# A sharded encoder block: eight x buffers, weight loads queued behind x pieces, rope tables by slice, two query projections while x loads

## The chip, the cores and the metric

One Trainium2 chip, 8 cores, one program on all of them. Each core takes one batch element and computes the output of one half of its 2048 tokens (1024 tokens); keys and values are computed for all 2048. The metric is the device time of the slowest core in microseconds. The profile is that of the slowest core, core 2.

## The reference, cut to what matters

```
h    = rms_norm(x, norm_gain)                       # x: (4, 2048, 2048) float32
proj = h @ w_in                                     # 2048 -> 11776 columns
qa, ka, va, ga, qb, kb, vb, gb, za, zb = split(proj)
qa, ka = axial_rotary(rms_norm(qa)), axial_rotary(rms_norm(ka))
ya = softmax_attention(qa, ka, va) * silu(ga)       # mixer A: 8 query heads, 2 kv heads, dense
qb, kb = partial_rotary(qb), partial_rotary(kb)
yb = mix of 3 dilated windows(qb, kb, vb) * silu(gb)  # mixer B: 12 heads in 3 groups
merged = sigmoid(za + b0) * (ya @ w_branch_a) + sigmoid(zb + b1) * (yb @ w_branch_b)
out = rms_norm(x + merged @ w_out, final_gain)
```

## The kernel before

Everything is kept transposed: features on the 128 partitions, tokens along the free axis. `hT` is the normalised input, 16 chunks of 128 features by 2048 tokens in bfloat16. Tokens come in four slices of 512; **s** is the slice. The input x comes as 16 pieces `xt[g]` of 1 MB, g = 4s + q: piece g holds feature chunks 4q to 4q+3 of slice s, 8 KB for each partition.

The head of the kernel is what the change touches. It is written as generators ("streams") that yield small groups of instructions. A planner (`Streams.run`) keeps its own clock for each engine and for the DMA, with fixed costs for each kind of instruction, and at each step emits the group whose planned start less a bonus is earliest. The result is one fixed instruction list for each engine, run in that order on the chip: an engine whose next instruction waits for a semaphore holds everything behind it. The same holds for the two queues that issue DMAs, SP (x, tables, gains) and POOL (weights, with a cast from float32 to bfloat16). A group that only sets a flag is emitted together with the instructions of the same yield.

The streams of the head:

- `head_sums`: for each x piece a Square on ScalarE into one of two scratch areas (weight slots 6 and 7), and four matmuls with a matrix of ones that add the squares up in one PSUM bank for each slice. 64 matmuls in all. The matrix of ones is a part of the constant table `cbf`, which comes by DMA.
- `head_scale`: for each slice Ln and Exp on ScalarE give 1/rms; then 16 `scalar_tensor_tensor` on VectorE scale x into `hT` (four for each piece). After the fourth of piece g its buffer is free and `xload(g+5)` is issued on SP: there are 5 buffers.
- `kv_proj`: for each slice 32 matmuls of 512 columns for the two key heads ("k0" to "k3" below), each four behind the scaling of its piece, then 64 matmuls of 256 columns for the values ("v0" to "v3"). The keys go through `rope_post` (Square, one matmul, Ln, Exp, then five VectorE operations), which holds a PSUM bank of pool `pj` until its first VectorE operation.
- `projA`: query and gate projections of mixer A, 32 matmuls of 512 columns for each of q(h) and g(h), in the order q0, g0, q1, g1 and so on. q0 and g0 may start when 8 pieces are scaled; the rest waits for `kv_done`.

Pool `pj` has five PSUM banks; the projections leave one of them free for the small matmul of `rope_post`. Attention of mixer A (`attA_S`, `attA_PV`) needs `kv_done` for its output banks; it then runs interleaved with the remaining projections. At the start, SP issues x pieces 0 to 4, three small tables and the two rope tables of 1 MB each; POOL issues `cbf` and then the first weights, each behind the landing of an x piece (lines 500 to 511):

```
for g in (1, 2, 3, 3):
    w_issue(xbk[g])
```

Of the kernel before, what the change touches and what calls it, by code (L numbers as in the profile page):

```python
# [7 lines left out]
F32 = mybir.dt.float32  # L8
# [314 lines left out]
def build_nc(debug=False, stop_after=None):  # L323
# [24 lines left out]
    with es:  # L348
# [19 lines left out]
        stat = sb("s_stat", [128, 64], F32)  # L368
        pb = [es.enter_context(nc.psum_tensor("pb%d" % i, [128, 512], F32)) for i in range(8)]
# [3 lines left out]
        ones_bf = cbf[:, 128:256]  # L373
# [107 lines left out]
        rope_all = ["ropeC", "ropeS"]  # L481
# [8 lines left out]
        xbs += [g4(gain[:]), g4(af(10752, 12800))]  # L490
        xbk += [["gain"], ["xb4"]]
        NXB = len(xbs)
# [4 lines left out]
        def xload(g):  # L497
            S.dma("sp", xbs[g % NXB], xt_d[g].rearrange("p (k n) -> p k n", k=4), "x%d" % (g % NXB), writes=xbk[g % NXB])

        S.dma("sp", gnt[:], gn_d, "c_gnt", writes=["gnt"])  # L500
        S.dma("pool", cbf[:], cbf_d, "c_cbf", writes=["cbf"])
        MEMSET(eps_t[:], EPS, ["eps"])
        MEMSET(one_t[:], 1.0, ["one"])
        for g in range(NXB):
            xload(g)
        for g in (1, 2, 3, 3):
            w_issue(xbk[g])
        S.dma("sp", qkg[:], qkg_d, "c_qkg", writes=["qkg"])
        S.dma("sp", mb[:], mb_d, "c_mb", writes=["mb"])
        for s_ in range(2):  # L510
            S.dma("sp", rope[:, s_, :], ropeA_d[s_], "c_rope%d" % s_, writes=[rope_all[s_]])
# [13 lines left out]
        def head_sums():  # L525
            for s in range(4):
                bank = yield from X.alloc("S")
                for q in range(4):
                    g = 4 * s + q
                    yield from ge("xl", g + 1 - NXB)  # L530
                    ACT(sqs[g % 2], xbs[g % NXB], AF.Square, xbk[g % NXB], [("w", 6 + g % 2)])
                    yield
                    for j in range(4):
                        MM(pb[bank][:], ones_bf, sqs[g % 2][:, j, :], (q == 0 and j == 0), (q == 3 and j == 3),
                           [("w", 6 + g % 2), "cbf"], [PS(bank)], inc=(j == 3))
                    yield
                X.setf(("ss", s), bank + 1)
            X.setf("sums_done")

        def head_scale():  # L540
            rs_ = rsx[:]
            for s in range(4):
                yield from X.until(lambda: ("ss", s) in X.flags)
                bank = X.flags[("ss", s)] - 1
                ACT(rs_, pb[bank][:], AF.Ln, [PS(bank), "eps"], ["rs0"], scale=1.0 / D, bias=eps_t[:, 0:1])
                X.free("S", bank)
                yield
                ACT(rs_, rs_, AF.Exp, ["rs0"], ["rs0"], scale=-0.5)
                yield
                for q in range(4):  # L550
                    g = 4 * s + q
                    for j in range(4):
                        k = 4 * q + j
                        STT(hT[:, k, s * 512:(s + 1) * 512], xbs[g % NXB][:, j, :], gnt[:, k:k + 1], rs_,
                            xbk[g % NXB] + ["rs0", "gnt"], [("hT", k, s)])
# [23 lines left out]
        def rope_post(bank, t0, gc, dst, dkey, gate, done):  # L579
# [4 lines left out]
            MM(pb[b2][:], ones_bf, sqv[i], True, True, [("sq", i), "cbf"], [PS(b2)])  # L584
# [14 lines left out]
            TT(t1, qn, rope[:, 0, t0:t0 + 512], ALU.mult, ["qn", "ropeC"], ["t1"])  # L599
            yield  # L600
            yield from X.alloc("t2")
            TT(t2[0:64], qn[64:128], rope[64:128, 1, t0:t0 + 512], ALU.mult, ["qn", "ropeS"], ["t2a"])
            yield
            TT(t2[64:128], qn[0:64], rope[0:64, 1, t0:t0 + 512], ALU.mult, ["qn", "ropeS"], ["t2b"])
# [12 lines left out]
        def kv_proj():  # L617
            wkv = [W(tag, 0) for tag in (("ka", 0), ("ka", 1), ("va", 0), ("va", 1))]
            assert [w_[1][1] for w_ in wkv] == [0, 1, 2, 3]
            for s in range(4):  # L620
# [11 lines left out]
                for kvh in range(2):  # L632
                    fork(rope_post(kb[kvh], t0, 1, kaTs[kvh][:, t0:t0 + 512], ("kaT", kvh, s), always,
                                   partial(X.setf, ("k", kvh, s))), 0.3, "kpost")
                vb = []
                for i in range(2):
                    vb.append((yield from X.alloc("pj", 1)))
                for i in range(2):
# [16 lines left out]
                    fork(v_ev(), 0.3, "v_ev")  # L655
            X.setf("kv_done")
# [46 lines left out]
        def projA():  # L703
            yield from ge("sc", 8)
            for h in range(8):
                if h == 1:
                    yield from ge("sums_done", 1)
                    yield from ge("kv_done", 1)
                w = getw(("qa", h), 1 if h == 0 else 7)
                for sl in range(2):  # L710
                    b = yield from X.alloc("pj", 1)
                    yield from mm16(w, sl * 512, 512, b, 0.25)
                    fork(rope_post(b, sl * 512, 0, qaTs[h % 2][:, sl * 512:(sl + 1) * 512], ("qaT", h % 2, sl),
                                   lambda h=h: X.get("S_done") >= h - 1, partial(q_done, h, sl)), 0.3, "qpost")
                    yield
                w = getw(("ga", h), 0 if h == 0 else 7)
                for sl in range(2):
                    b = yield from X.alloc("pj", 1)
                    yield from mm16(w, sl * 512, 512, b, 0.25)
                    fork(silu_post(b, sgas[h % 2][:, sl * 512:(sl + 1) * 512], ("sga", h % 2, sl),  # L720
                                   lambda h=h: X.get("E_done") >= 2 * (h - 1), partial(X.setf, ("sg", h, sl))), 0.1, "silu")
# [9 lines left out]
        def attA_S():  # L731
            yield from ge("sc", 15)
# [24 lines left out]
            yield  # L757

        def attA_PV():
            yield from ge("Oready", 1)  # L760
            for h in range(8):
                vtok = vatoks[h // 4]
                for qb in range(2):
                    for kc in range(16):
# [5 lines left out]
                        MM(pb[7][:], ones_bf, pbufs[p], (kc == 0), (kc == 15), ["cbf", ("pbuf", p)], [PS(7)])  # L770
# [55 lines left out]
        def toB():  # L826
# [6 lines left out]
            S.alias(("bt2", 1), [("std", 1)])  # L833
            for i in range(2):
                S.dma("sp", rope[0:64, i, :], ropeB_d[i], "c_rope%d" % i, writes=[rope_all[i]])
# [23 lines left out]
        def kq_post(bank, t0, n_, n, own):  # L859
# [10 lines left out]
            TT(bt1[a][0:64, 0:n_], pb[bank][0:64, 0:n_], rope[0:64, 0, t0:t0 + n_], ALU.mult, [PS(bank), "ropeC"], [("bt1", a)])  # L870
            yield
            c = yield from X.alloc("bt2")
            TT(bt2[c][0:64, 0:n_], swp[w][0:64, 0:n_], rope[0:64, 1, t0:t0 + n_], ALU.mult, [("swp", w), "ropeS"], [("bt2", c)])
# [36 lines left out]
        def trans(n):  # L910
# [15 lines left out]
            X.setf("trans", n + 1)  # L926

        def projB():
            for n in range(12):
# [5 lines left out]
                for fam, sls in (("kb", ksl), ("vb", ksl), ("qb", ((0, 512), (512, 512)))):  # L935
                    w = getw((fam, g, hs))
                    for (t0, n_) in sls:
# [10 lines left out]
                if g == 2:  # L948
                    w = getw(("gb", hs))
                    for sl in range(2):  # L950
# [9 lines left out]
        def attB_S():  # L960
# [38 lines left out]
            yield  # L999

        def attB_PV():
            yield from ge("E_done", 16)
            X.pools["O"] += [6, 7]
            for n in range(12):
# [3 lines left out]
                for qq in range(2 if g == 2 else 4):  # L1008
# [5 lines left out]
                    if g == 2:  # L1014
# [6 lines left out]
                        MM(pb[lb][:], ones_bf, P_, True, True, ["cbf", pk], [PS(lb)])  # L1021
# [13 lines left out]
                    MM(pb[ob][:, 256:512], ones_bf, P_[:, 256:512], True, False, ["cbf", pk], [PS(ob)], inc=False)  # L1035
                    MM(pb[ob][:, 256:512], ones_bf, P_[:, 0:256], False, True, ["cbf", pk], [PS(ob)])
# [12 lines left out]
                X.bump("PB_done")  # L1049
                if g == 2:  # L1050
# [90 lines left out]
        def merge_head():  # L1141
            for i, nm in enumerate(("za", "zb")):
                w = W((nm, 0), 3)
                for s in range(2):
# [20 lines left out]
        def gain_load():  # L1165
            yield from ge("sc", 14)
# [184 lines left out]
```

How the kernel before makes its waits and increments, by code:

```python
            def body(engine, prog=prog):  # L213
                for fn, waits, inc in prog:
                    for (s, v) in waits:
                        engine.wait_ge(s, v)
                    if fn is not None:
                        ins = getattr(engine, fn[0])(**fn[1])
                        if inc is not None:
                            ins.then_inc(inc[0], inc[1])
```

## Time and profile before

| | us |
|---|---|
| median of 3 runs (1243.16 to 1353.65) | 1243.62 |
| the profiled execution, its own time | 1246.01 |
| its span, first to last instruction of core 2 | 1244.4 |
| spans of the eight cores | 1235.9 to 1244.4 |
| PE busy | 1171.7 (94%) |
| ACT busy | 517.8 (42%) |
| DVE busy | 494.5 (40%) |
| share of PE in the chain that ended last | 90% |

Engines: PE is TensorE, DVE VectorE, ACT ScalarE, POOL GpSimd, SP SyncE. Busy shares are of the span. A matmul is counted busy until its modelled end, so two neighbours overlap, and a PE that is 100% busy can still run at half its clock: the granted clock is a row of its own. Some matmul records (about 2%) are missing in this trace. Nearly all instructions carry line 218, where the planner's lists are emitted, so operations are told apart by their tiles: `s_wsl<-xt tile` is a Square, `s_hT<-` a scaling, `pb<-s_wsl,s_cbf` a sum, `pb<-s_hT,s_wsl` a projection, `pb<-s_wsl,s_hT` a value projection.

### The profile page before, as it was taken

The page shows a single profiled execution, that of the slowest core. Times are in us where ns is not written, and L with a number is a line of the kernel's source. Part 1 is how long each engine was busy: PE and PEld are TensorE (multiplying, and loading weights), DVE is VectorE, ACT ScalarE, POOL GpSimd, SP SyncE. Part 2 cuts the span into 40 slices and gives each one's busy share as a digit, 9 for nine tenths or more (in the row PEclk, how much of TensorE's full clock was granted, in tenths as well). Part 3 has the DMA queues.
Part 4 walks back from the last instruction along what each step waited for, and adds up shares of the span by engine and source line. Part 5 has one row for each costly group of instructions (what it writes and reads, how often), then busy time and mean ns, then how long its engine had stood idle before and what let it go on. Part 6 is the DMA issues. An engine that isn't in the chain of part 4 may idle for free.

```text
span 1244.4 us, 17003 instructions; the slowest of 8 cores (1235.9 to 1244.4 us)
## 1 busy us (share of the span) xinstructions
PE 1171.7 (94%) x5889; PEld 561.7 (45%) x6004; DVE 494.5 (40%) x728; ACT 517.8 (42%) x899; POOL 79.6 (6%) x165
## 2 busy tenths in 40 slices
PE   2777999999999999999999999989999999999997
PEld 0323644444444454455455445444444444444443
DVE  0558443333332246556365365541221211212245
ACT  3345367777787654444354354331111111111222
POOL 1000010000000000000000000001111111110000
PEclk8787999999999999999999999999999999999999
DMA  9945161221113122333332331034666645439524
GB/s 224 260 137 168 28 98 28 35 35 34 28 24 68 35 42 45 66 54 51 52 54 50 54 66 31 1 47 81 110 99 109 110 73 84 77 54 250 150 102 169
DMA packets 27171, 102.13 MB, mean 82 GB/s; under 512 B 3408, under 2 KB 5456, under 8 KB 23504
## 3 DMA queue, kind: packets, MB, share of 16 engines
q0 software_dynamic: 20304, 63.27, 30.8%
q1 hardware_dynamic: 6784, 37.78, 8.9%
q8 instruction: 50, 0.82, 0.3%
q14 instruction: 33, 0.27, 0.1%
HBM read 155.90 MB, written 8.39 MB: 132 GB/s over the span
## 4 chain that ended last, share of the span: by engine, by line
PE 90%; DMA 5%; DVE 3%; issue 2%; ACT 1%; SPq 0%; DVEq 0%; ACTq 0%
PE pb L218 90%; DMA s_arena<-xt 3%; DMA s_gain<-xt 2%; DVE s_hT L218 1%; DVE s_arena L218 1%; DMA s_yaT<-xt 1%; ACT s_wsl L218 0%; ACT s_rs L218 0%; SPq L218 0%; DVEq L1249 0%; ACT s_arena L218 0%; DVE s_yaT L218 0%; DVEq L216 0%; ACT s_stat L218 0%; ACTq L216 0%
## 5 line engine op out<-in xcount | busy, mean ns | idle before, releaser
L218 PE MATMUL pb<-s_hT,s_wsl 128*128 128x512 bf16 (+2 forms) x3380 | 742.1, 371 | 9.6 <-DVE s_hT L218 3.4
L218 PEld LDWEIGHTS pb<-s_hT,s_wsl 128*128 128x128 bf16 x3456 | 330.4, 98 | 383.3 <-issue 27.3
L218 ACT ACTIVATE s_arena<-pb 128x512 bf16<-128x512 f32 (+5 forms) x600 | 329.2, 579 | 309.6 <-PE pb L218 249.3
L218 PE MATMUL pb<-s_arena 128*128 128x512 bf16 (+3 forms) x822 | 187.9, 317 | 3.8 <-DVE s_arena L218 2.9
L218 DVE TENSOR_TENSOR s_arena<-pb,s_arena 128x512 f32<-128x512 f32 x96 | 77.8, 811 | 267.0 <-PE pb L218 265.0
L218 ACT ACTIVATE s_arena<-pb,s_mb 128x512 f32<-128x512 f32 x64 | 43.7, 687 | 241.8 <-PE pb L218 241.8
L218 DVE TENSOR_TENSOR s_arena<-s_arena 64x512 bf16<-64x512 f32 (+2 forms) x144 | 111.6, 775 | 43.6 <-ACT s_arena L218 36.7
L218 PE MATMUL pb<-s_arena,s_cbf 128*128 128x512 bf16 (+1 forms) x344 | 117.5, 360 | 4.6 <-DVE s_arena L218 3.4
L218 POOL DMA_DIRECT2D s_wsl<-w_in x92 | 48.8, 531 | 953.4 <-PE pb L218 934.5
L218 PEld LDWEIGHTS pb<-s_arena 128*128 128x128 bf16 x832 | 71.5, 98 | 73.1 <-issue 5.2
L218 DVE TENSOR_TENSOR s_arena<-s_arena,s_rope 128x512 f32<-128x512 f32 (+3 forms) x136 | 90.1, 662 | 4.4 <-DVE s_arena L218 0.6
L218 DVE COPY s_arena<-pb 128x512 f32<-128x512 f32 (+3 forms) x56 | 35.6, 635 | 113.2 <-PE pb L218 113.2
L218 PE MATMUL pb<-s_wsl,s_cbf 128*128 128x512 bf16 x61 | 25.7, 558 | 42.9 <-ACT s_wsl L218 23.3
L218 PE MATMUL pb<-s_yaT,s_wsl 128*128 128x512 bf16 x251 | 57.4, 379 | 0.3
L218 ACT ACTIVATE s_arena<-s_arena 128x512 f32<-128x512 f32 x80 | 49.9, 628 | 18.1 <-DVE s_arena L218 12.9
L218 DVE TENSOR_TENSOR s_arena<-pb,s_rope 64x512 f32<-64x512 f32 (+1 forms) x64 | 41.0, 641 | 36.5 <-ACT s_arena L218 28.2
L218 PE MATMUL pb<-s_hT,s_arena 128*128 128x512 bf16 x251 | 55.2, 379 | 0.3
L218 PEld LDWEIGHTS pb<-s_arena,s_cbf 128*128 128x128 bf16 x352 | 33.1, 98 | 37.4 <-issue 6.0
L218 DVE SCALAR_TENSOR_TENSOR s_arena<-pb,s_qkg,s_arena 128x512 f32<-128x512 f32 x24 | 18.0, 749 | 79.4 <-ACT s_arena L218 66.7
L218 PEld LDWEIGHTS pb<-s_hT,s_arena 128*128 128x128 bf16 x256 | 25.0, 98 | 30.2
L218 PEld LDWEIGHTS pb<-s_yaT,s_wsl 128*128 128x128 bf16 x256 | 25.0, 98 | 30.2
L218 DVE TENSOR_TENSOR s_arena<-s_arena,pb 128x512 f32<-128x512 f32 x24 | 16.4, 685 | 51.6 <-PE pb L218 31.4
(55 smaller groups left out, 467.8 us busy)
## 6 DMA issues: line engine op xcount, KB each, us to landing
s_wsl<-w_in POOLq DMA_DIRECT2D x92, 512.0 KB, 5.5
y<-s_arena SPq DMA_DIRECT2D x16, 512.0 KB, 2.7
s_yaT<-xt SPq DMA_DIRECT2D x7, 1024.0 KB, 8.1
s_wsl<-wba POOLq DMA_DIRECT2D x16, 256.0 KB, 4.7
s_hT<-xr SPq DMA_DIRECT2D x4, 1024.0 KB, 16.4
s_hT<-wout POOLq DMA_DIRECT2D x8, 512.0 KB, 34.0
s_ybT<-xt SPq DMA_DIRECT2D x3, 1024.0 KB, 15.0
s_gain<-xt SPq DMA_DIRECT2D x3, 1024.0 KB, 18.6
```

Of the source, the lines that this page charges most:

```text
L218: ins = getattr(engine, fn[0])(**fn[1])
```

## The change

- `ones_t`, a tile of its own filled by a memset on VectorE, takes the place of the ones in `cbf`; the two other memsets move from POOL to VectorE.
- Eight areas hold x: those before, and the last slice's part of `hT` (two buffers, used for pieces 6 and 7, as 8 rows of 1 KB for each partition) and an area that later holds the gates (`sga`). Pieces 0 to 7 are loaded with no wait; piece 8 follows when piece 0 is scaled, and so on by the map `XNEXT`.
- SP issues pieces 0 to 5, rope slice 0, pieces 6 and 7, rope slice 1; the rope slices 2 and 3 follow behind pieces 13 and 15. POOL issues the key weights behind the landing of pieces 2 and 3, the value weights both behind piece 5, the weights of q0 and q1 behind pieces 13 and 15, and `cbf` after these.
- `projA` runs q0 and q1 (from 10 scaled pieces on), then waits for `kv_done`, then g0, g1, q2, g2 and so on.
- Additional `yield`s: flags and weight issues are emitted as groups of their own and no longer with the next instructions.

```diff
-        for h in range(8):
-            wlist.append((("qa", h), wsrc(w_in, QA0 + h * 128), 16))
-            wlist.append((("ga", h), wsrc(w_in, GA0 + h * 128), 16))
+        for nm, base, h in [("qa", QA0, 0), ("qa", QA0, 1), ("ga", GA0, 0), ("ga", GA0, 1)] + \
+                [(nm, base, h) for h in range(2, 8) for nm, base in (("qa", QA0), ("ga", GA0))]:
+            wlist.append(((nm, h), wsrc(w_in, base + h * 128), 16))
...
+        for i in range(2):
+            xbs.append(hT[:, 8 * i:8 * i + 8, 1536:2048].bitcast(F32))
+            xbk.append([("hT", k, 3) for k in range(8 * i, 8 * i + 8)])
+        xbs += [g4(af(10752, 12800)), g4(af(6144, 8192))]
+        xbk += [["xb4"], ["xb5"]]
+        XBUF = (0, 1, 2, 3, 6, 7, 4, 5, 0, 1, 2, 3, 6, 7, 0, 1)
...
-        for g in range(NXB):
+        S.dma("sp", qkg[:], qkg_d, "c_qkg", writes=["qkg"])
+        MEMSET(ones_t[:], 1.0, ["ones"], eng="dve")
...
+        for g in range(4):
             xload(g)
-        for g in (1, 2, 3, 3):
-            w_issue(xbk[g])
...
+        w_issue(XK[2])
+        w_issue(XK[3])
+        xload(4)
+        xload(5)
+        rope_load(0)
+        w_issue(XK[5])
+        w_issue(XK[5])
+        xload(6)
+        xload(7)
+        rope_load(1)
...
                 X.setf(("ss", s), bank + 1)
+                yield
...
-                    if g + NXB < 16:
-                        xload(g + NXB)
-                    X.bump("xl")
+                    if g in XNEXT:
+                        xload(XNEXT[g])
+                        X.setf(("xl", XNEXT[g]))
+                    if g == 5 or g == 9:
+                        rope_load(2 if g == 5 else 3)
+                    if g == 9:
+                        w_issue(XK[13])
+                        w_issue(XK[15])
+                        S.dma("sp", mb[:], mb_d, "c_mb", writes=["mb"])
+                        S.dma("pool", cbf[:], cbf_d, "c_cbf", reads=XK[15], writes=["cbf"])
...
-            yield from ge("sc", 8)
-            for h in range(8):
-                if h == 1:
+            yield from ge("sc", 10)
+            for nm, h in [("qa", 0), ("qa", 1), ("ga", 0), ("ga", 1)] + [(nm, h) for h in range(2, 8) for nm in ("qa", "ga")]:
+                if (nm, h) == ("ga", 0):
+                    yield from ge("kv_done", 1)
                     yield from ge("sums_done", 1)
-                    yield from ge("kv_done", 1)
```

## Rows read from the trace of the kernel before

**Rows 1.** The page, busy tenths and granted clock in 40 slices of 31.1 us.
```profile
PE   2777999999999999999999999989999999999997
PEclk8787999999999999999999999999999999999999
DMA  9945161221113122333332331034666645439524
```

**Rows 2.** Busy time by stretch: stretch, length, each engine (instructions), clock, DMA share, GB/s.
```profile
30.00:60.00 30.00, 22.54 (x108) 11.13 (x110) 17.62 (x26) 11.07 (x14) 0.00 (x0) 0.78 1.00 274
...
106.80:155.20 48.40, 48.10 (x296) 30.61 (x302) 29.57 (x45) 18.13 (x30) 1.59 (x3) 0.91 0.29 60
155.20:403.00 247.80, 246.64 (x1126) 112.23 (x1148) 87.03 (x127) 186.68 (x335) 10.70 (x22) 1.00 0.26 44
```

**Rows 3.** Groups of PE by shape, 0 to 106.76 us: the sums.
```profile
L218 PE MATMUL pb<-s_wsl,s_cbf 128*128 128x512 bf16 x57 | 23.8, 553 | 41.6 <-ACT s_wsl L218 22.1 <-DMA s_cbf<-cbf 14.3 <-ACT s_arena L218 4.9
```

**Rows 4.** Timeline, start and us: two stretches of full clock, then of values.
```profile
395.45 1.89 PE L218 MATMUL pb<-s_hT,s_wsl 128*128 128x512 bf16 x8
...
397.18 0.38 PE L218 MATMUL pb<-s_arena 128*128 128x512 bf16 x1
...
113.46 3.66 PE L218 MATMUL pb<-s_wsl,s_hT 128*128 128x256 bf16 x32
117.17 3.68 PE L218 MATMUL pb<-s_hT,s_wsl 128*128 128x512 bf16 x15
```

**Rows 5.** Timeline of ACT: Squares of pieces 2, 3, 4, 5, 7; brackets: idle before.
```profile
17.66 1.91 ACT L218 ACTIVATE s_wsl<-s_ybT 128x2048 bf16<-128x2048 f32 x1 [1.20 <-DMA s_ybT<-xt]
21.73 1.91 ACT L218 ACTIVATE s_wsl<-s_gain 128x2048 bf16<-128x2048 f32 x1 [2.16 <-DMA s_gain<-xt]
28.64 1.91 ACT L218 ACTIVATE s_wsl<-s_arena 128x2048 bf16<-128x2048 f32 x1 [5.00 <-DMA s_arena<-xt]
...
53.95 1.91 ACT L218 ACTIVATE s_wsl<-s_yaT 128x2048 bf16<-128x2048 f32 x1 [4.79 <-DMA s_yaT<-xt]
...
59.31 1.91 ACT L218 ACTIVATE s_wsl<-s_ybT 128x2048 bf16<-128x2048 f32 x1 [0.99 <-DMA s_ybT<-xt]
```

**Rows 6.** Timeline of DVE: scaling of slices 1 and 3, a key's operations.
```profile
65.19 2.74 DVE L218 SCALAR_TENSOR_TENSOR s_hT<-s_arena,s_gnt,s_rs 128x512 bf16<-128x512 f32 x4 [10.78 <-ACT s_rs L218]
...
98.91 0.74 DVE L218 SCALAR_TENSOR_TENSOR s_arena<-pb,s_qkg,s_arena 128x512 f32<-128x512 f32 x1
99.76 2.13 DVE L218 TENSOR_TENSOR s_arena<-s_arena,s_rope 128x512 f32<-128x512 f32 x3
101.99 0.69 DVE L218 TENSOR_TENSOR s_arena<-s_arena 128x512 bf16<-128x512 f32 x1
102.60 0.74 DVE L218 SCALAR_TENSOR_TENSOR s_arena<-pb,s_qkg,s_arena 128x512 f32<-128x512 f32 x1
...
118.20 2.73 DVE L218 SCALAR_TENSOR_TENSOR s_hT<-s_yaT,s_gnt,s_rs 128x512 bf16<-128x512 f32 x4
```

**Rows 7.** DMA, issued 14.9 to 15.2: first weight; KB, us from issue to landing.
```profile
s_wsl<-w_in POOLq DMA_DIRECT2D x1, 512.0 KB, 11.6
```

**Rows 8.** DMA queues, 34 to 46 us (packets, MB, share): weights beside x and rope.
```profile
q0 software_dynamic: 281, 1.02, 51.3%
q1 hardware_dynamic: 275, 2.00, 50.2%
```

**Rows 9.** DMA queues, 28.5 to 33 us: weights beside the two small tables.
```profile
q0 software_dynamic: 191, 0.67, 91.3%
q1 hardware_dynamic: 194, 0.15, 13.9%
```

**Rows 10.** The page, DMA issues: weights of three sizes, KB each, us to landing.
```profile
s_wsl<-w_in POOLq DMA_DIRECT2D x92, 512.0 KB, 5.5
...
s_wsl<-wba POOLq DMA_DIRECT2D x16, 256.0 KB, 4.7
...
s_wsl<-wbb POOLq DMA_DIRECT2D x16, 128.0 KB, 5.0
```

**Rows 11.** DMA, issued 70.6 to 70.8: piece 10, one piece ahead of it.
```profile
s_yaT<-xt SPq DMA_DIRECT2D x1, 1024.0 KB, 7.3
```

More of the change, by code:

```diff
@@ L479, in rk @@
             return rope_all
-        rope_all = ["ropeC", "ropeS"]
+        rope_all = [("rope", s_) for s_ in range(4)]
         def g4(ap2d):
@@ L529, in head_sums @@
                     g = 4 * s + q
-                    yield from ge("xl", g + 1 - NXB)
-                    ACT(sqs[g % 2], xbs[g % NXB], AF.Square, xbk[g % NXB], [("w", 6 + g % 2)])
+                    yield from X.until(lambda: g < 8 or ("xl", g) in X.flags)
+                    n = XB[g].shape[2]
+                    ACT(sqs[g % 2] if n == 512 else sqs[g % 2].rearrange("p k (u n) -> p (k u) n", n=n), XB[g], AF.Square, XK[g],
+                        [("w", 6 + g % 2)])
                     yield
@@ L534, in head_sums @@
                         MM(pb[bank][:], ones_bf, sqs[g % 2][:, j, :], (q == 0 and j == 0), (q == 3 and j == 3),
-                           [("w", 6 + g % 2), "cbf"], [PS(bank)], inc=(j == 3))
+                           [("w", 6 + g % 2), "ones"], [PS(bank)], inc=(j == 3))
                     yield
                 X.setf(("ss", s), bank + 1)
+                yield
             X.setf("sums_done")
@@ L583, in rope_post @@
             b2 = yield from X.alloc("pj")
-            MM(pb[b2][:], ones_bf, sqv[i], True, True, [("sq", i), "cbf"], [PS(b2)])
+            MM(pb[b2][:], ones_bf, sqv[i], True, True, [("sq", i), "ones"], [PS(b2)])
             X.free("sq", i)
@@ L712, in projA @@
                     yield from mm16(w, sl * 512, 512, b, 0.25)
[L713 to L721, printed above, removed]
+                    if nm == "qa":
+                        fork(rope_post(b, sl * 512, 0, qaTs[h % 2][:, sl * 512:(sl + 1) * 512], ("qaT", h % 2, sl),
+                                       lambda h=h: X.get("S_done") >= h - 1, partial(q_done, h, sl)), 0.3, "qpost")
+                    else:
+                        fork(silu_post(b, sgas[h % 2][:, sl * 512:(sl + 1) * 512], ("sga", h % 2, sl),
+                                       lambda h=h: X.get("E_done") >= 2 * (h - 1), partial(X.setf, ("sg", h, sl))), 0.1, "silu")
                     yield
@@ L731, in attA_S @@
         def attA_S():
-            yield from ge("sc", 15)
+            yield from ge("sc", 13)
             for i in range(4):
@@ L756, in attA_S @@
                 X.bump("S_done")
-            yield
+                yield
         def attA_PV():
@@ L926, in trans @@
             X.setf("trans", n + 1)
+            yield
         def projB():
@@ L998, in attB_S @@
                 X.bump("SB_done")
-            yield
+                yield
         def attB_PV():
@@ L1049, in attB_PV @@
                 X.bump("PB_done")
+                yield
                 if g == 2:
@@ L1143, in merge_head @@
                 w = W((nm, 0), 3)
+                yield
                 for s in range(2):
@@ L1165, in gain_load @@
         def gain_load():
-            yield from ge("sc", 14)
+            yield from ge("sc", 16)
             S.dma("sp", gain[:], gf_d, "c_gain", writes=["gain"])
```

64 lines of the change are left out of this document (39 added, 25 removed).

## The prediction

> **What bounds the kernel now.** I read the page first. Its slices say that PE is full at full clock from the fourth slice on, and that the first three (to 93 us) have an idle PE, a lowered clock and a DMA that stops and starts [rows 1]. The busy times by stretch sharpen it: from 155 to 403 us PE works 246.64 of 247.80 us at clock 1.00, with ACT and DVE below it, while 30 to 60 us has 22.54 of 30 us at 0.78 [rows 2]. So the change can only win in the head, and there the measure is how much TensorE work is done by when.
>
> The head's work up to `kv_done` and two projections is 268 matmuls of 512 columns (64 sums, 128 for keys, 64 for q and g, 12 small ones) and 256 of 256 columns. At full clock eight of the first kind take 397.18 − 395.45 = 1.73 us, 0.216 each; 32 of the second took 117.17 − 113.46 = 3.71 us, 0.116 each [rows 4]. That is 57.9 + 29.7 = 87.6 us. It is done at 155.2 us, so the head loses **67.6 us**.
>
> What the PE waits for is x. The sums alone stand behind 41.6 us of idle PE, 22.1 of it for Squares, which wait for pieces, and 14.3 for `cbf` [rows 3]. Piece 3 is squared at 21.73, piece 4 only at 28.64, piece 5 at 53.95 and piece 7 at 59.31 [rows 5], because piece 5 waits for a buffer and then stands behind the rope tables and six weights. Slice 1 is scaled from 65.19 on; slice 3 ends at 118.20 + 2.73 = 120.9 [rows 6].
>
> **The change part by part.**
>
> *Start.* Without `cbf` beside them the first pieces come earlier. Its 0.34 MB cost between nothing and, at the pace of weights beside x (1.02 MB in 12 us [rows 8]), 4 us; I take 2, as it shares the engines for the early part of that time only. Piece 2 (squared at 17.66 before) then lands at 15.5, piece 3 at 18.2 (no key weight runs beside it until late; bounds 17 and 21.7). The three memsets on DVE run before DVE has work: nothing.
>
> *Slice 0.* From the Square of a slice's last piece to its scaling took 65.19 − 59.31 = 5.9 us [rows 5, 6]. Scaling starts at 24.2 and, at 2.66 us for each piece, ends at 34.9. Pieces 4 and 5 share the engines with the two key weights, 6 us for each pair of a piece and a weight [rows 8]: 24.2 and 30.2. The first weight needs 11.6 us from its issue at 15.6 [rows 7], the second some 4 more; k0 is done by 37. Rope slice 0 lands by 33, before k0's keys need it; the tables by slice cost nothing while that holds, and would delay k0's posts alone, not PE.
>
> *Pieces 6 and 7 and the value weights.* Both weights wait on POOL for piece 5; only the query weights and `cbf` are queued behind them there. The trace has no transfer with 1 KB rows on SP's queue. What it shows is how two queues share: in 28.5 to 33 us the weights' queue sent 191 packets and the other 194, though these were tiny (0.15 MB in all), and the weights moved 0.67 MB in 4.5 us [rows 9]; beside 8 KB packets it was also one to one, 281 to 275 [rows 8]. So packet goes for packet, whatever the size, and beside 1 KB rows a weight takes 512 KB at 0.67 MB in 4.5 us, 3.5 us. Of a lone weight's 5.5 us some 3 to 4 do not grow with its size (512 KB take 0.8 us more than 256 [rows 10]); so 30.4 + 3 + 2 × 3.5, both value weights are there at 40.5. The other end is 11.6 + 6 us from 30.4, that is 48. I take 40.5, since small packets stood in rows 9. Piece 7 then lands at about 44.
>
> The Trainium skill says otherwise in "DMA: Bandwidth & Descriptors", section "Queues, rings and completion order": an engine drains a whole packet, typically 9 to 17 descriptors, from one ring before it turns to the next. By that the 1 KB rows would go many at a turn, the value weights would come near the late end, and the sum would be some 7 us longer; the equal counts of rows 9 speak against it.
>
> *Slice 1.* v0 stands ahead of the sums of piece 7 in the planner's order (it plans the value weights at 36 and piece 7 at 42 us by its own costs), and TensorE runs in order. v0 takes 64 × 0.116 = 7.4 us and 2 more for a start at low clock: 50. Then the sums, Ln and Exp: scaling from **52.7** to 63.4, against 65.19 before.
>
> *Slices 2 and 3.* Pieces 8 to 11 are queued on SP behind rope slice 1 and land by 56. Slice 2 is scaled 1.6 us after slice 1 (both use one tile for 1/rms): 65 to 75.7. k1's posts follow on DVE, 0.74 + 2.13 + 0.69 us for each head [rows 6], 5 us of them before slice 3. Piece 15 waits for piece 9's scaling, 70.4, and with one piece ahead lands 7.3 us later [rows 11], 77.7; 5.9 us on, slice 3 is scaled from 83.6 to **94.3**, against 120.9. The weights of q0 (behind piece 13, 62 us) and q1 (behind 15) come at 68 and 84; neither is waited for, as banks are later.
>
> *Banks.* When q0 asks (10 pieces scaled) a value bank has just come free, so q0 holds it and later a second; with k2's two and the one kept free, v2 waits for the first DVE operation of k2, which stands behind slice 3 and the rest of k1's posts: 94.3 + 2.1 + 0.7 = 97.1. Until then PE has done 64 sums, k0 to k2, q0 and 6 small matmuls, 198 × 0.216, and v0 and v1, 128 × 0.116, together 57.6 us; lost 39.5. From there v2, k3, v3 and q1 keep PE full as the same kind of work did from 106.8 to 155.2, where clock 0.91 cost 0.09 × 48.4 = 4.4 us [rows 2].
>
> *The rest.* g0 and g1 are the same 64 matmuls later, in PE's full stretch; their weights wait for scratch slots 6 and 7, free at 80, long before. `cbf` now comes at about 85; mixer B is the first to use it. The mask and bias tables likewise. The `yield`s change PE's order by a few matmuls; between −2 and +2 us, taken as nothing: PE idles 1.2 us of 248 there [rows 2].
>
> **Sum.** Lost 39.5 + 4.4 = 43.9 instead of 67.6: 23.7 us. The profiled execution has 1246.01 us (its span 1244.4 and 1.6 around it); 1246.0 − 23.7 = 1222.3. The median of the runs, 1243.62, lies 2.4 below that execution, so the forecast is **1220**, 1214 to 1226 with the small terms.
>
> **Rivals.**
>
> *Banks do not hold (better).* If the planner places k2's posts ahead of slice 3, v2 does not wait: PE is out of work from 92 to 97 otherwise, 5 us; and if v0 does not stand before piece 7's sums, slice 1 starts at 50, 3 us earlier. Then 1212. For it: slice 3 waits for piece 15 and DVE has that gap. Against: k2 ends too late for it by my count.
>
> *Queues share by bytes (less).* The value weights come at 48, v0 ends at 57.5, slice 1 starts at 60.2, 7.5 us later: 1227. For it: piece 5's x packets and weights in rows 8 share the time about evenly. Against: rows 9.
>
> *Rows of 1 KB are dear (slower).* Pieces 6 and 7 are 2048 rows of 1 KB, 16 times 128. A load of 128 such rows (the smallest weights) takes 5.0 us to land, twice and four times the bytes 4.7 and 5.5 [rows 10]. As 8 KB rows the two pieces take 6 us, 0.4 for each 128 KB; as the difference of the two larger weights, 0.8. If each 128 rows cost half of the 5.0 us, the pieces take 40 us, slice 1 and all behind it come 34 later: 1254. From 1.9 us for each 128 rows on the gain is gone. Against: the landing hardly depends on size, so nearly all of the 5.0 us is paid once.
>
> **Chances.** Forecast 0.46, banks 0.22, bytes 0.26, rows of 1 KB 0.06. Two per cent, about what a measurement of this kernel can tell from no change, is 24.9 us, at 1218.7: just under the forecast. Four tenths of the forecast's own case, the banks' case and a little of the bytes' one lie below it: faster 0.43. Slower by 2% needs 1268.5, half of the dear rows: 0.03. The rest is 0.54. The range of 8 in 10 leaves out the tip of the better case and the dear rows: 1209 to 1231.
>
> **What would show it.** Square of piece 3 near 18, of piece 7 near 44; v0's first matmul near 41; scaling of slice 1 from 53, of slice 3 until 94; a PE gap before v2 near 92 to 97; `kv_done` some 24 us before 155. If slice 1 starts after 58, look at the value weights and v0 ahead of the sums; if piece 7 lands after 55, at the rows of 1 KB. A PE that is no longer full at clock 1.00 after 155 would make the whole argument wrong.

## The result, and the profile after

The kernel after the change takes **1233.43 us** (median, 1232.14 to 1356.32) beside 1244.51 (1243.16 to 1353.65) for the kernel before, measured together: ratio **0.9911**, 95% interval 0.9889 to 0.9934. It is 0.9% faster, less than the 2% that counts as a difference here. The forecast of 1220 and its range of 1209 to 1231 miss it: half of the gain is missing. The profiled execution has 1233.84 us, a span of 1231.8 on core 6. For two of the runs below, e0 and e11, no ratio stands, since in most of their executions the cores of a die ran at a lower clock; of them the profiled execution alone is used.

The slices of the page, busy tenths and granted clock, after:

```profile
PE   2898999999999999999999999899999999999997
...
PEclk8898999999999999999999999989999999999999
DMA  9991712221122232332332430025655654439524
```

Beside [rows 1]: the three 7s of the head have become 8, 9 and 8. The 8 of PE that the kernel before has in slice 27 (the way into the merge) now stands in slice 26, and the clock has a new 8 behind it, in slice 27 (801 to 831 us). The busy times by stretch (columns as in [rows 2]):

```profile
30.00:60.00 30.00, 23.23 (x121) 12.62 (x122) 17.35 (x27) 14.25 (x15) 0.00 (x0) 0.84 1.00 272
60.00:80.00 20.00, 17.64 (x113) 10.81 (x110) 15.84 (x25) 14.28 (x15) 0.53 (x1) 0.99 0.86 257
80.00:106.80 26.80, 21.23 (x86) 9.22 (x87) 23.57 (x35) 11.25 (x18) 2.13 (x4) 0.84 0.71 142
106.80:155.20 48.40, 48.40 (x283) 27.84 (x282) 22.93 (x35) 22.01 (x39) 3.71 (x7) 0.99 0.48 76
155.20:403.00 247.80, 247.32 (x1161) 112.04 (x1159) 84.38 (x125) 189.05 (x339) 8.58 (x18) 1.00 0.20 35
```

From 106.8 us on TensorE is full at 0.99 (before 0.91), so the 4.4 us that the forecast kept for a low clock are not paid. But from 80 to 106.8 it idles 5.6 us, at a granted clock of 0.84.

**Milestones.** From the timeline of every core I read when slice 0's scaling starts, slice 1's starts, slice 3's ends, the values of slice 3 end (`v3`), mixer A's last output is written, and the first matmul with `wba` starts (the merge). Means over eight cores, us:

```
                               sc 0   sc 1  sc 3 end   v3 end   A end   merge    span
before                         31.1   64.7    119.8    153.1    447.3   827.8   1240.2
after                          24.7   54.8     99.3    136.0    432.0   815.9   1228.8
e1_banks_after                 24.8   54.7     98.9    135.7    431.6   811.5   1223.8
e2_banks_before                31.1   64.3    119.4    151.6    445.9   828.8   1241.3
e3_queries_late                24.7   54.5     97.9   *109.6    425.3   804.8   1217.2
e4_before_queries_late         31.2   64.6    119.1   *129.5    442.1   822.5   1235.2
e5_six_buffers                 24.7   63.5    111.1   *123.2    438.7   822.2   1234.4
e6_nine_buffers                24.7   57.5     94.7   *115.0    430.6   810.1   1223.7
e7_sums_first                  24.5   55.6     96.7   *117.8    433.0   811.2   1223.8
e8_one_query_early             24.8   54.4     99.1   +128.5    432.5   814.9   1228.0
e9_late_yields_undone          24.5   54.6     98.4    135.2    429.5   812.7   1225.8
e10_weights_earlier            25.4   53.7     97.4   *109.1    424.6   803.7   1217.2
e11_values_behind_sums         24.6   53.2     99.3   *113.0    428.5   807.7   1220.0
e12_scores_late                24.8   54.5     99.2    132.9    429.5   809.0   1221.1
e13_queries_late_no_yields     24.8   55.1     98.4   *110.0    423.9   804.1   1216.6
```

At * the 64 matmuls of two early projections (13.8 us at the pace of [rows 4]) come later, at + 32 of them. The head of e2 is that of the kernel before, and its `v3` still ends 1.5 us earlier, so a single point is good to 1.5 us; the length from `v3` to A's end repeats to 0.1 us (before and e2, after and e1). A gain of 17.1 us at `v3` shrinks to 15.3 at A's end (447.3 − 432.0), 11.9 at the merge and 11.4 at the end. So three things are to be explained: why the head gave 17 and not 23.7, what mixer A lost (1.8), and what the way into the merge lost (3.4).

**The head.** SP's queue, DMA issues, start and length:

```profile
5.98 22.82 SPq L218 DMA_DIRECT2D s_hT<-xt  x2
28.85 10.04 SPq L218 DMA_DIRECT2D s_rope<-ropeA  x1
39.11 1.23 SPq L218 DMA_DIRECT2D s_yaT<-xt  x2
40.59 0.70 SPq L218 DMA_DIRECT2D s_ybT<-xt  x1
41.54 0.33 SPq L218 DMA_DIRECT2D s_gain<-xt  x1
```

Issuing takes some 0.4 us, but the two pieces in rows of 1 KB hold SP for 22.8 us and a quarter of the rope tables for another 10. Pieces 8 to 11 are issued at 39.1 to 41.5, though their first buffer is free at 27. Piece 11, with 20.8 us from issue to landing, is there at 62.3. The Squares of pieces 3, 6, 7, 11 and 15 on ACT, and the scalings of slices 1, 2 and 3 on DVE:

```profile
18.51 1.91 ACT L218 ACTIVATE s_wsl<-s_gain 128x2048 bf16<-128x2048 f32 x1 [1.55 <-DMA s_gain<-xt]
45.47 1.89 ACT L218 ACTIVATE s_wsl<-s_hT 128x2048 bf16<-128x2048 f32 x1
48.15 1.90 ACT L218 ACTIVATE s_wsl<-s_hT 128x2048 bf16<-128x2048 f32 x1
62.57 1.91 ACT L218 ACTIVATE s_wsl<-s_gain 128x2048 bf16<-128x2048 f32 x1 [1.58 <-PE pb L218]
81.80 1.91 ACT L218 ACTIVATE s_wsl<-s_yaT 128x2048 bf16<-128x2048 f32 x1 [1.67 <-DMA s_yaT<-xt]
```
```profile
54.44 5.39 DVE L218 SCALAR_TENSOR_TENSOR s_hT<-s_arena,s_gnt,s_rs 128x512 bf16<-128x512 f32 x8 [2.48 <-ACT s_rs L218]
69.29 5.39 DVE L218 SCALAR_TENSOR_TENSOR s_hT<-s_yaT,s_gnt,s_rs 128x512 bf16<-128x512 f32 x8 [4.16 <-ACT s_rs L218]
88.10 5.39 DVE L218 SCALAR_TENSOR_TENSOR s_hT<-s_arena,s_gnt,s_rs 128x512 bf16<-128x512 f32 x8 [2.18 <-ACT s_rs L218]
93.41 5.38 DVE L218 SCALAR_TENSOR_TENSOR s_hT<-s_yaT,s_gnt,s_rs 128x512 bf16<-128x512 f32 x8
```

Slice 1 is 1.7 us later than forecast, slice 2 4.3, slice 3 4.5. What stands ahead of slice 2's scaling is not the late piece. The Square of piece 11 waits for TensorE (1.58 us, as on six of the eight cores), since the sums of piece 9 still read its scratch area. ACT does the Square of piece 8 right behind slice 1's Exp, and from then on TensorE has no gap: the sums of pieces 8, 9, 10 and 11 (`s_ones`) stand between the matmuls of k1, and the last end at 67.6.

```profile
54.25 3.69 ACT L218 ACTIVATE s_wsl<-s_yaT 128x2048 bf16<-128x2048 f32 x2
56.28 1.18 PE L218 MATMUL pb<-s_wsl,s_ones 128*128 128x512 bf16 x4 [3.50 <-ACT s_wsl L218]
57.26 4.32 PE L218 MATMUL pb<-s_hT,s_wsl 128*128 128x512 bf16 x12
61.42 1.03 PE L218 MATMUL pb<-s_wsl,s_ones 128*128 128x512 bf16 x4
...
66.60 1.03 PE L218 MATMUL pb<-s_wsl,s_ones 128*128 128x512 bf16 x4
```
```profile
56.28:67.63 11.35, 11.35 (x45) 4.84 (x46) 8.85 (x14) 7.39 (x4) 0.00 (x0) 0.85 0.96 336
```

The next gap is the one in front of `v2`. TensorE, from the last query matmuls to `v2` (the line with 128x256), and two operations of DVE. The first frees the bank for the matmul at 101.11, the second ends q0's rope:

```profile
98.43 0.38 PE L218 MATMUL pb<-s_arena,s_ones 128*128 128x512 bf16 x1 [0.34 <-ACT s_arena L218]
101.11 0.38 PE L218 MATMUL pb<-s_arena,s_ones 128*128 128x512 bf16 x1 [2.30 <-DVE s_arena L218]
104.14 1.44 PE L218 MATMUL pb<-s_arena 128*128 128x512 bf16 x3 [2.65 <-DVE s_arena L218]
105.37 4.18 PE L218 MATMUL pb<-s_wsl,s_hT 128*128 128x256 bf16 x24
```
```profile
100.22 0.74 DVE L218 SCALAR_TENSOR_TENSOR s_arena<-pb,s_qkg,s_arena 128x512 f32<-128x512 f32 x1
...
103.30 0.69 DVE L218 TENSOR_TENSOR s_arena<-s_arena 128x512 bf16<-128x512 f32 x1
```

`v2` starts at 105.4; the forecast had 97.1. Right ahead of it stand three matmuls of mixer A's scores, and they wait for DVE until 104.1, for q0's rope. That they stand there goes back to the change itself: its full diff also lets mixer A's scores start from 13 scaled pieces on, where the kernel before has 15. The list of the change above does not have this edit.

**The way into the merge**, TensorE of the slowest core, before (first block) and after (second):

```profile
804.37 12.90 PE L218 MATMUL pb<-s_hT,s_wsl 128*128 128x512 bf16 x58
817.10 0.63 PE L218 MATMUL pb<-s_arena 128*128 128x64 bf16 x16
817.57 1.89 PE L218 MATMUL pb<-s_hT,s_wsl 128*128 128x512 bf16 x8
819.30 0.40 PE L218 MATMUL pb<-s_arena 128*128 128x64 bf16 x8
819.53 2.75 PE L218 MATMUL pb<-s_hT,s_wsl 128*128 128x512 bf16 x11
```
```profile
787.34 7.07 PE L218 MATMUL pb<-s_hT,s_wsl 128*128 128x512 bf16 x32
794.25 0.63 PE L218 MATMUL pb<-s_arena 128*128 128x64 bf16 x16
796.27 0.39 PE L218 MATMUL pb<-s_arena 128*128 128x64 bf16 x8 [1.39 <-DVE s_arena L218]
...
798.64 13.42 PE L218 MATMUL pb<-s_hT,s_wsl 128*128 128x512 bf16 x48 [1.76 <-DVE s_arena L218]
811.89 0.40 PE L218 MATMUL pb<-s_arena 128*128 128x64 bf16 x8
```

Before, the first merge gates fill the gaps between the last small matmuls of mixer B. After, only mixer B's own 32 stand there: TensorE waits for DVE, and then takes 13.42 us for 48 matmuls in one block (0.280 each at a granted clock of 0.78, 0.216 at full clock).

### The profile page after: what moved, and what is told of

It is laid out like the page before. It is cut to its first block, busy times and chain, and to the rows that moved or that the text cites. A ratio compares the mean times of both kernels' runs of the same rounds, so it can differ in the third digit from the quotient of the medians.

```text
span 1231.8 us, 17175 instructions; the slowest of 8 cores (1226.0 to 1231.8 us)
## 1 busy us (share of the span) xinstructions
PE 1172.6 (95%) x6004; PEld 561.9 (46%) x6004; DVE 495.4 (40%) x731; ACT 517.9 (42%) x899; POOL 79.5 (6%) x163
## 4 chain that ended last, share of the span: by engine, by line
PE 93%; DVE 2%; DMA 2%; ACT 1%; issue 1%; DVEq 0%; SPq 0%; ACTq 0%; POOLq 0%
PE pb L218 93%; DVE s_arena L218 2%; DMA s_gain<-xt 1%; DMA s_wsl<-w_in 1%; DVE s_hT L218 1%; ACT s_arena L218 0%; ACT s_wsl L218 0%; DVEq L1292 0%; SPq L218 0%; ACT s_rs L218 0%; DVE s_yaT L218 0%; DVEq L216 0%; ACT s_stat L218 0%; ACTq L216 0%; DVE s_stat L218 0%
## 5 line engine op out<-in xcount | busy, mean ns | idle before, releaser
L218 PE MATMUL pb<-s_hT,s_wsl 128*128 128x512 bf16 (+1 forms) x3456 | 756.0, 373 | 11.9 <-DMA s_wsl<-w_in 7.9
L218 PE MATMUL pb<-s_arena 128*128 128x512 bf16 (+3 forms) x832 | 191.0, 318 | 8.4 <-DVE s_arena L218 7.8
L218 PE MATMUL pb<-s_arena,s_ones 128*128 128x512 bf16 (+1 forms) x352 | 121.3, 360 | 6.0 <-DVE s_arena L218 4.6
L218 DVE TENSOR_TENSOR s_arena<-s_arena,pb 128x512 f32<-128x512 f32 x24 | 16.5, 686 | 99.3 <-ACT s_arena L218 84.8
L218 PEld LDWEIGHTS pb<-s_arena,s_ones 128*128 128x128 bf16 x352 | 33.1, 98 | 39.9 <-issue 9.4
L218 PE MATMUL pb<-s_wsl,s_ones 128*128 128x512 bf16 x64 | 19.3, 431 | 22.0 <-ACT s_wsl L218 22.0
```

The lines of the kernel that those rows point to most:

```text
L218: ins = getattr(engine, fn[0])(**fn[1])
```

## The experiments

Ratios are to the kernel before, run beside each. "Late" in a label means behind `kv_done`.

**The change once more.**

> The changed kernel again, as the yardstick of this job. Its head (up to the last value matmul of slice 3) was 17 us shorter than before on the mean of the cores (131.5 against 148.6), its end only 11.5. Both theories expect the same here: 0.991 of before, 1233 us, with some 115 us from the last wait of the third mixer-B head slot (705) to the first branch-A matmul of the merge (819.9), where before has 107.7.

All milestones repeat to 0.6 us.

**Names of banks.** `merge_head` takes PSUM banks by name. On the kernel after, and in the other sense on the kernel before:

```
-ZB = ([0, 1], [2, 7], [3, 4], [5, 6])
+ZB = ([1, 0], [2, 7], [3, 4], [5, 6])     # e1, on the kernel after
+ZB = ([2, 0], [1, 7], [3, 4], [5, 6])     # e2, on the kernel before
```

> The changed kernel; merge_head names its PSUM banks in another order, [1,0],[2,7] for [0,1],[2,7]. Nothing else. Theory 'bank name': 5 to 7 us of the head's gain are lost at the end of mixer B, because the bank that the first merge-gate projection is written to is still held by a gate that waits for its SiLU, so that 28 matmuls which filled PE's waits before now come in one block behind it, and the last PV group behind that. Then the stretch from the third slot's last wait to the merge falls from 115 to about 108 us, and the time to 1227 or 1228. Rival 'head only' (the end of mixer B costs the same either way, the missing microseconds are lost elsewhere): 1233, unchanged.

> The kernel before; merge_head names its banks [2,0],[1,7] for [0,1],[2,7], by which PE's list at the end of mixer B becomes that of the changed kernel: 48 merge-gate matmuls in one block ahead of the last PV group. Theory 'bank name': the kernel before gets 5 to 7 us slower with it, 1250, and its stretch to the merge goes from 107.7 to about 114.5. Rival 'head only', or that it belongs to the additional yields: 1244, unchanged.

e1: 1231.09 us, 0.9898 [0.9883, 0.9913]; from A's end to the merge 379.9 us instead of 383.9, close to before's 380.5. e2: 1246.25, 1.0027 [1.0018, 1.0036]; 382.9 instead of 380.5. The theory holds in both directions: the loss of 3.4 us here comes from the name of the bank that the first merge gate asks for. (That a gate of mixer B still holds this bank is read from the waits for DVE above.) The size was set too high (5 to 7); it is 4.0 and 2.4. In the time this is not resolved: the intervals of e1 and of the kernel after overlap, though e1's mean span is 5.0 us shorter.

**Queries late.** On the kernel after, and on the kernel before:

```
 def projA():
-    yield from ge("sc", 10)       # e4, before: ge("sc", 8)
+    yield from ge("kv_done", 1)
```

> The changed kernel; projA waits for kv_done before q0, so that no query is projected while x loads. PE's list has the end of mixer B as it was before with this edit. Theory 'early queries block the banks' (q0 holds two banks, v2 stands behind its post-processing on VectorE): v2 starts at about 98 instead of 105, kv_done comes some 14 us earlier (the 64 query matmuls are not in it), and the time is that of the bank-name kernel or up to 3 us below, 1225 to 1228. Rival 'early queries fill PE' (without them TensorE idles while x loads): the time is 4 to 8 us above the bank-name kernel, 1232 to 1236.

> The kernel before, with its own early projections (q0 and g0, from 8 scaled pieces on) put behind the end of keys and values; nothing else. Theory "early queries hold banks, whatever the rest": they cost in the kernel before too. Slice 3 is scaled at 120.9 there and v3 ends at 153; without the 64 early matmuls (13.8 us) v3 ends by 131, and 131 + 13.8 = 145: 8 us gained, 1236. Rival "only the change's order, two queries ahead of v2, makes them dear": the kernel before used the time in which TensorE waited for x, so nothing is gained, 1243 to 1246, or up to 5 us lost.

e3: **1221.14 us, 0.9824 [0.9811, 0.9837]**, better than both kernels, and better than the theory said (1225 to 1228). `v3` ends at 109.6, with the 13.8 us of query work at 123.4 instead of 136.0; some of that comes back (A's end is 6.7 us earlier), and the merge gains 4.5 more, as the last matmuls of mixer B and the first gates again come in before's order (60 matmuls in a row, from 777 us on). TensorE has no gap in front of `v2` any more:

```profile
80.00:109.60 29.60, 28.54 (x195) 18.90 (x194) 26.99 (x41) 13.01 (x19) 3.17 (x6) 1.00 0.83 165
```

e4: 1239.94, 0.9976 [0.9966, 0.9986]: the early projections (there q0 and g0) cost something in the kernel before too, 3 us (5.0 in the mean span), not the 8 expected. So neither side is quite right: early projections cost in both kernels, 5.2 us at A's end before and 6.7 after.

**One query early**: q0 early, q1 behind `kv_done`.

```
+                if (nm, h) == ("qa", 1):
+                    yield from ge("kv_done", 1)
                 if (nm, h) == ("ga", 0):
-                    yield from ge("kv_done", 1)
```

> The changed kernel with q0 alone early (from 10 scaled pieces on) and q1 behind the end of keys and values. Theory "two PSUM banks that q0 takes hold v2, q1 only fills in": v2 still starts near 105, PE's idle time from 98 to 105 stays, and the time is 1231 to 1235. Rival "each early query costs its half": v2 starts as before, but v3 ends 3 to 4 us earlier than with both (counted with q1's 6.9 us of work), and the time is 1226 to 1229.

1232.69 us, 0.9919 [0.9906, 0.9933]: as the kernel after. The gap in front of `v2` is there as before (on its slowest core `v2` starts at 108.9, three score matmuls ahead of it, 2.65 us of waiting for DVE). q1 is free; what holds `v2` comes with q0, by the scores that wait for it (next run).

**Scores late**: both queries early, mixer A's scores behind `kv_done`.

```
 def attA_S():
-    yield from ge("sc", 13)
+    yield from ge("kv_done", 1)
```

> The changed kernel with both queries early; mixer A's scores may start only behind the end of keys and values (before: from 13 scaled pieces on), so that the three score matmuls no longer stand ahead of v2. The order in which the merge is reached also changes with it, to the kernel before's (60 gate matmuls in one run), worth 4 to 5 us by the run with bank names. Theory "v2 has its bank at 101 and stands behind the scores": v2 starts at 101 to 102 instead of 105.4, v3 ends 3 to 4 us earlier, with the tail 1225 to 1228. Rival "it is the bank": v2 still starts at 104 to 105.5 behind q0's second post, and the time is 1229 to 1231, by the tail alone.

1224.91 us, 0.985 [0.9835, 0.9866]. TensorE of its slowest core:

```profile
102.00 0.38 PE L218 MATMUL pb<-s_arena,s_ones 128*128 128x512 bf16 x1 [2.31 <-DVE s_arena L218]
102.78 6.17 PE L218 MATMUL pb<-s_wsl,s_hT 128*128 128x256 bf16 x40 [0.40 <-ACT s_arena L218]
```

`v2` follows 0.78 us behind the matmul that needed a bank, and no longer 4.26 us (101.11 to 105.37). Over eight cores `v3` ends 3.1 us earlier and the merge comes in before's order. This tells the two apart: `v2` had its bank at 101 to 102 and only stood behind the scores in TensorE's order. The three scores cost it 3.5 of the 4.3 us. No run puts the gate of the scores back to 15 alone.

**Six buffers**, on e3: none in `hT`; pieces 6 and 7 wait for pieces 0 and 1.

```
-XBUF = (0, 1, 2, 3, 6, 7, 4, 5, 0, 1, 2, 3, 6, 7, 0, 1)
+XBUF = (0, 1, 2, 3, 6, 7, 0, 1, 2, 3, 6, 7, 0, 1, 2, 3)
```

> The changed kernel with its queries late, and with six x buffers: pieces 6 and 7 no longer go into slice 3 of hT in rows of 1 KB, but wait for pieces 0 and 1 to be scaled (27 and 30 us). Theory "the two areas bring little, as their rows are slow and block SP's queue": SP issues no DMA for 22 us any more, piece 7 lands at 36 to 42 instead of 48, v3 ends as in the run with late queries (109.6), and the time is 1219 to 1224. Rival "the two areas carry a good part of the head's gain": pieces 6 to 15 come 6 to 10 us later, slice 1 is scaled after 60, and the time is 1228 to 1232.

1241.76 us, 0.9996 [0.9967, 1.0025]. My theory falls: this run is 20 us slower than e3, more than even the rival had (1228 to 1232). SP indeed issues at once:

```profile
6.09 1.34 SPq L218 DMA_DIRECT2D s_rope<-ropeA  x2
28.29 2.99 SPq L218 DMA_DIRECT2D s_yaT<-xt  x2
```

But four pieces in 8 KB rows now stand beside the value weights, which land 16.0 us after issue instead of 11.6, and `v0` ahead of the sums in TensorE's order waits for them, then runs at the lower clock (64 matmuls in 9.86 us; the granted clock is 0.50 from 48 to 54 us):

```profile
44.34 0.38 PE L218 MATMUL pb<-s_arena,s_ones 128*128 128x512 bf16 x1 [1.07 <-ACT s_arena L218]
48.80 9.86 PE L218 MATMUL pb<-s_wsl,s_hT 128*128 128x256 bf16 x64 [4.08 <-DMA s_wsl<-w_in]
58.50 1.03 PE L218 MATMUL pb<-s_wsl,s_ones 128*128 128x512 bf16 x4
```

Slice 1 is scaled 9 us later than in e3, and `v3` ends 13.6 later. Another 4 us are the merge, not x: from A's end to the merge this run takes 383.5 us (e3 379.5), with the kernel after's block of 48. At `v3` the two areas in `hT` are worth 13.6 of the 19.9 us that e3 has over e4, the kernel before with its queries late. Whether the weights are held up here by the rows of 8 KB, or by the pieces that SP, no longer halted, puts beside them, no run tells apart. The two queues from 30 to 42 us (packets, MB, share), after and then e5:

```profile
q0 software_dynamic: 324, 1.13, 54.1%
q1 hardware_dynamic: 1303, 1.48, 45.9%
```
```profile
q1 hardware_dynamic: 657, 2.30, 62.2%
q0 software_dynamic: 209, 0.73, 38.5%
```

**Nine and seven buffers**, on e3. e6 puts piece 6 into weight slots 4 and 5, 7 and 8 into `hT`; e7 uses no `hT`, and its values of slice 0 wait for slice 1's sums. As slots 4 and 5 hold x, the first query weights are issued later in both (behind the scaling of piece 15 in e6, 13 in e7); e6 also issues rope slice 1 ahead of piece 7:

```
+XBUF = (0, 1, 2, 3, 6, 7, 8, 4, 5, 0, 1, 2, 3, 6, 7, 8)     # e6; 8 is wsl[:, 4:6]
...
+XBUF = (0, 1, 2, 3, 6, 7, 8, 0, 1, 2, 3, 6, 7, 8, 0, 1)     # e7
+                if s == 0:                                   # e7, e11: ahead of v0
+                    yield from X.until(lambda: ("ss", 1) in X.flags)
```

> The changed kernel with its queries late, and with nine x buffers: piece 6 goes into weight slots 4 and 5 in rows of 8 KB, pieces 7 and 8 into slice 3 of hT, so that the last three pieces wait for pieces 4, 5 and 6 (scaled at 57 to 63) instead of 8 and 9 (72 to 75); the first query weights come behind slice 3's scaling. Theory "TensorE is full from 57 us on, x no longer sets the end": pieces 14 and 15 land some 8 us earlier, slice 3 is scaled from 81 instead of 87.5, v3 still ends at 108 to 110 and the time is 1219 to 1223. Rival "the last pieces still set the end": v3 ends 5 to 7 us earlier, 1214 to 1216.

> The changed kernel with its queries late, and with seven x buffers, none of them in hT: piece 6 in weight slots 4 and 5, piece 7 behind piece 0. The values of slice 0 wait until the sums of slice 1 are through. All x rows are then 8 KB. Theory "what is left of the head is lost ahead of 57 us, by slow rows and by v0 ahead of the sums": piece 7 lands by 38, the sums follow k0 at 44, and slice 1 is scaled from 52.4, right behind k0's posts, instead of 54.8; TensorE is full from there, v3 ends 2 to 4 us earlier than 109.6, and the time is 1217 to 1219. Rival "x bandwidth sets it": later pieces come later by as much as these come earlier, 1221 to 1224.

e6: 1229.21, 0.9892 [0.987, 0.9914]; e7: 1229.52, 0.9895 [0.9876, 0.9914]. Both are 8 us slower than e3, and neither theory of either run gave that. In e6 slice 3 ends 3.2 us earlier and `v3` 5.4 later, as TensorE halts in the middle of `v2`:

```profile
93.33 3.65 PE L218 MATMUL pb<-s_wsl,s_hT 128*128 128x256 bf16 x32
99.44 3.65 PE L218 MATMUL pb<-s_wsl,s_hT 128*128 128x256 bf16 x32 [2.46 <-DVE s_arena L218]
```

DVE runs in order: with x there sooner, slice 3's scaling goes ahead of k1's and k2's own work, and the banks that this work would free are missing for `v2`. In e3 both of k1's first operations (80.30 and 84.06) stand ahead of slice 3's scaling; in e6 one does (83.45), and the second comes behind it at 98.55. e7 shows the same 2.46 us. The rest of the 5.4 us is not taken apart; in e6 slice 1 is already 3.0 us later.

**The values behind the sums alone**, on e3 with its eight buffers.

> The changed kernel with its queries late; the values of slice 0 wait until the sums of slice 1 are through (eight buffers as in the changed kernel). The forecast had v0 ahead of piece 7's sums as a delay of slice 1. Theory "that order costs": slice 1 is scaled from 52.4, right behind k0's posts on DVE, instead of 54.8; 1218 to 1220. Rival "TensorE has no other work before piece 7, so that v0 there is free and v0 later pushes k1": TensorE idles from 44 to 50 and v3 ends 4 to 6 us later than 109.6, 1224 to 1227.

By the milestones slice 1 is scaled 1.3 us earlier and `v3` ends 3.4 us later: the rival holds, somewhat smaller than expected (4 to 6): on balance `v0` ahead of piece 7's sums costs nothing.

**Weights one piece earlier**, on e3.

```
-w_issue(XK[2]); w_issue(XK[3]) ... w_issue(XK[5]); w_issue(XK[5])
+w_issue(XK[1]); w_issue(XK[2]) ... w_issue(XK[3]); w_issue(XK[4])
```

> The changed kernel with its queries late, and with each of the four first weights queued one piece earlier: the key weights behind pieces 1 and 2 instead of 2 and 3, the value weights behind 3 and 4 instead of 5. Theory "TensorE's first 45 us wait for weights": the second key weight lands at 28 to 29 instead of 32.5, the values' at 38 instead of 42, k0 is done by 39 instead of 42.6, and the time is 1217 to 1219. Rival "x sets the head, and weights beside the first pieces delay it": piece 3 is squared at 21 instead of 19.9, slice 0 and all behind it come 1 to 2 us later, 1222 to 1225.

1222.81, 0.9838 [0.9823, 0.9852], and the mean span is e3's. Slice 0 starts 0.7 us later, slice 1 0.8 earlier: both theories have their effect, and they cancel.

**Late yields undone**, on the kernel after: six `yield`s behind the head are undone (projections, transposes, scores and outputs of B, and `merge_head`).

> The changed kernel without the additional yields behind the head (in the projections of B, its transposes, scores and outputs, and at the merge's start). Theory of the forecast, "they move a few matmuls and cost nothing": the time from the end of v3 to the end of attention A stays at 296.0 (294.2 in the kernel before), 1232 to 1235 in all. Rival "they cost attention its 1.7 us": 294.2 and 1230 to 1232.

1232.26, 0.9912 [0.9897, 0.9927]. From `v3` to A's end it takes 294.2 us, before's length, instead of 296.0, so the yields cost mixer A its 1.8 us. In the time of the slowest core this is not resolved.

**Both**: e3 without the late yields.

> The changed kernel with its queries late and without the late yields. Theory "both costs add up": attention A is 1 to 2 us shorter than in the run with late queries alone (315.7 from the end of v3 to its end, the two queries' work in it), 1219 to 1221. Rival "the yields cost only where the early queries had put the orders out of step": 1221 to 1223.

1222.61, 0.9827 [0.9813, 0.9841], e3's within their intervals, though A is again shorter (313.8 instead of 315.7). e3 stays the best version.

## Why the prediction was wrong, point by point

```
step                              forecast        measured (core 6)
piece 3 squared                   18.2            18.5
slice 0 scaled                    24.2 to 34.9    24.2 to 34.9
both value weights there          40.5            42.2 (issue 28.9 + 13.3)
v0                                41 to 50        43.9 to 51.9
piece 7 landed                    44              45.9 (6.7 + 39.2)
slice 1 scaled from               52.7            54.4
slice 2 scaled from               65              69.3
slice 3 scaled                    83.6 to 94.3    88.1 to 98.8
v2 starts                         97.1            105.4
v3 ends (155.1 before)            131.5           135.6
low clock from v2 on              4.4             0
after v3's end                    as before       6.9 more
```

- **Start, slice 0, pieces 6 and 7, value weights: right,** within 2 us. For the weights this was luck, since the reason was wrong. "Packet goes for packet, whatever the size" is refuted: in 30 to 42 us the queues sent 324 weight packets beside 1303 others, and the shares of time were 54 and 46%. Packet for packet, as in [rows 8, 9], is not the rule that holds across sizes; nearer to it is a share of the time. Neither does the time divide evenly in every case: in e5 it is 38 to 62. The Trainium skill, "DMA: Bandwidth & Descriptors", section "Queues, rings and completion order", has typically 9 to 17 descriptors drained from one ring at a turn; the trace goes that way, with 4 packets to 1 (whether a packet of the profile is one descriptor is not shown), but the delay that I worked out from it (7 us) did not come.
- **The rival "rows of 1 KB are dear"** is rejected for the transfer: the two pieces land at 42.9 and 45.9. In 42.5 to 45 us these rows, nearly alone, move at 342 GB/s. What they hold up is SP, for 22.8 us, and everything queued behind them.
- **Slices 2 and 3: 4.4 us late.** "Pieces 8 to 11 land by 56" failed: piece 11 lands at 62.3, as its issue stood behind SP's halt, which goes with the 1 KB rows (e5). But the chain of the trace does not run through that piece. What cost the time is "slice 2 is scaled 1.6 us after slice 1": it gave the sums of slice 2 no time on TensorE. They stand between k1's matmuls there, TensorE is full from 56.3 to 67.6 at a granted clock of 0.85, and slice 2 is scaled 4.2 us behind slice 1's end (65.1 to 69.3). Slice 3 comes with the same delay (4.5). This is read from the trace alone: no run moved these sums, and none took the halt away and left the rest.
- **"Banks": the mechanism right, the sum one wait short.** 98.8 and three more operations on DVE, 0.7 each, give 100.9 for the first bank that is freed behind slice 3, and the matmul that needs it starts at 101.1. Then, until 4.3 us behind that matmul, three scores of mixer A that the planner put ahead of `v2`, waiting for q0's work on DVE. I had named what `v2` needs and not what stands ahead of it on TensorE, and I had left out that the change lets the scores start two pieces sooner. e12 shows it: without them `v2` starts 0.8 us behind that matmul, so they cost 3.5. e3 and e8 point at q0 ahead of `kv_done` as the root: q1 alone moved behind it returns nothing, both moved return 6.7 us at A's end.
- **"The `yield`s ... taken as nothing" and "the rest" as unchanged: wrong,** and this is the larger part on the slowest core (6.9 of 11.1 us missing; 5.7 of 12.3 in the means). The late yields cost 1.8 us of mixer A (e9). The new order of the head shifts which bank each later user holds, and 600 us on `merge_head` finds its named bank taken: 3.4 us (e1, e2). Small edits of the head decide it: e3 and e12 have before's length from A's end to the merge again, e5 has not.
- **Not paid: the 4.4 us of low clock.** TensorE was at 0.99 from 106.8 on.

In the means: 23.7 forecast, 4.4 more for the clock; less 6.1 as slice 3's end came forward by 20.5 us (119.8 to 99.3) instead of 26.6; less 3.8, as `v2` starts 6.6 us behind slice 3's end and not 2.8 (core 6), most of it the scores; less 1.8, 3.4 and 0.5 behind `v3`. That gives 12.5; 11.4 was measured. The 1.1 us between them is within the 1.5 to which a point in the table is good.

## What to carry to other kernels

When work is pulled ahead to fill a wait, list for each buffer and bank that it holds who asks for it next, and for the instruction that then waits, what stands ahead of it on its own engine. In a kernel whose order is planned ahead, an edit at the start can re-deal banks for everything behind it; a forecast of "the rest unchanged" needs a term of some us, and the instruction order at each later place where resources are taken by name should be compared. A faster supply (e6, e7) can lose time when an in-order engine then serves it ahead of the work that frees resources.

## What the runs showed of the hardware

- The issue of DMAs with many rows can hold SP's queue: 0.7 us for the first piece of 1024 rows of 1 KB, 22.1 for the second, 10.0 for a rope quarter behind it; behind x pieces in rows of 8 KB two rope quarters take 1.34 us in all (e5).
- The two value weights take 11.6 us to land beside rows of 1 KB and 16.0 beside rows of 8 KB (e5), while x moves 1.48 MB in the first case and 2.30 in the second. The weights' share of the time is 54.1 and 38.5%. It is not a matter of the rows alone: in the kernel before it was 51.3% beside rows of 8 KB [rows 8].
- The busy share does not tell the clock: from 106.8 to 155.2 us TensorE was busy for 48.1 of 48.4 us before, at a granted clock of 0.91 [rows 2], and for 48.4 after, at 0.99.
